# A decoder block on one core: which engine splits the weights of the last gate, and when

**Profile.** One profiled execution on the slowest core, in us unless ns is written; L12 is line 12 of the kernel. 1 busy time (PEld: TensorE's weight loads), 2 busy tenths in 40 slices (PEclk: granted clock), 3 DMA queues, 4 the chain that ended last, 5 costly groups with the idle time before them and its releaser, 6 DMA issues.

```text
span 1232.3 us, 16188 instructions
## 1 busy us (share of the span) xinstructions
PE 1095.6 (89%) x6806; PEld 524.2 (43%) x6806; DVE 345.8 (28%) x586; ACT 190.2 (15%) x350; POOL 122.5 (10%) x57
## 2 busy tenths in 40 slices
PE   7965899999999988889888988988988898988987
PEld 6964688643334333333333333333333333333336
DVE  3999656661111111111111111111111111111136
ACT  4422344021101000000010000000010000010033
POOL 3784332010000000000000000000000000000022
PEclk8987889999999999999999999999999999999999
DMA  9831114849999999999999999999999999999960
GB/s 299 256 102 69 69 69 162 354 182 419 425 428 429 428 429 428 428 430 427 428 430 428 428 429 429 428 429 429 429 428 428 430 427 428 430 429 426 428 263 35
DMA packets 52674, 439.66 MB, mean 357 GB/s; under 512 B 5003, under 2 KB 23971, under 8 KB 27556
## 3 DMA queue, kind: packets, MB, share of 16 engines
q1 hardware_dynamic: 52356, 438.19, 85.6%
q10 hardware_dynamic: 288, 1.05, 0.2%
HBM read 438.17 MB, written 1.05 MB: 356 GB/s over the span
## 4 chain that ended last, share of the span: by engine, by line
DMA 51%; PE 35%; DVE 11%; issue 1%; ACT 1%; SPq 0%; POOL 0%; POOLq 0%; DVEq 0%
DMA ring_low<-in_w_up 50%; PE bank L353 16%; DVE reg_d L1280 6%; PE bank L374 5%; PE bank L698 3%; PE bank L817 2%; PE bank L797 2%; PE bank L384 1%; PE bank L320 1%; DVE reg_f L1317 1%; PE bank L964 1%; DMA reg_c<-in_conv_w 1%; PE bank L728 1%; PE bank L727 1%; DVE reg_d L1270 0%
## 5 line engine op out<-in xcount | busy, mean ns | idle before, releaser
L353 PE MATMUL bank<-ring_low,wide 128*64 128x512 f32 x2016 | 455.3, 596 | 58.7 <-DMA ring_low<-in_w_up 54.1
L353 PEld LDWEIGHTS bank<-ring_low,wide 128*64 128x64 f32 x2016 | 137.9, 136 | 357.0 <-issue 235.8
L374 PE MATMUL bank<-ring_high,wide 128*64 128x512 f32 x1024 | 226.8, 595 | 21.3 <-ACT wide L442 21.3
L419 DVE TENSOR_SCALAR wide<-bank 128x512 f32<-128x512 f32 x32 | 22.1, 692 | 463.9 <-PE bank L353 463.9
L374 PEld LDWEIGHTS bank<-ring_high,wide 128*64 128x64 f32 x1024 | 70.7, 137 | 155.9 <-issue 127.9
L147 POOL TENSOR_TENSOR ring_parts<-ring_low,ring_parts 128x1024 fp32r<-128x1024 f32 (+1 forms) x4 | 13.4, 3385 | 926.4 <-ACT ring_parts L1169 926.4
L423 DVE TENSOR_SCALAR wide<-bank 128x512 f32<-128x512 f32 x32 | 22.1, 692 | 225.0 <-PE bank L353 225.0
L1280 DVE SCALAR_TENSOR_TENSOR reg_d<-reg_d,params 128x256 f32<-128x256 f32 x120 | 74.1, 693 | 0.0
L698 PE MATMUL bank<-x_parts_r,w_parts_a 128*128 128x256 f32 x480 | 64.2, 297 | 10.9 <-POOL w_parts_a L121 10.9
L121 POOL TENSOR_TENSOR w_parts_a<-ring_low,w_parts_a 128x2048 fp32r<-128x2048 f32 x10 | 62.7, 6278 | 60.7 <-ACT w_parts_a L1016 60.7
L698 PEld LDWEIGHTS bank<-x_parts_r,w_parts_a 128*128 128x128 f32 x480 | 62.5, 205 | 12.3 <-issue 12.3
(11 more groups left out here) (235 smaller groups left out, 788.7 us busy)
## 6 DMA issues: line engine op xcount, KB each, us to landing
ring_high<-in_w_down SPq DMA_DIRECT2D x64, 2048.0 KB, 21.8
ring_low<-in_w_up SPq DMA_DIRECT2D x64, 2048.0 KB, 25.6
ring_low<-in_w_gate SPq DMA_DIRECT2D x62, 2048.0 KB, 24.4
ring_low<-in_w_in SPq DMA_DIRECT2D x18, 1024.0 KB, 9.5
wide<-in_w_o SPq DMA_DIRECT2D x2, 2048.0 KB, 7.6
ring_low<-in_w_ple_gate SPq DMA_DIRECT2D x4, 1024.0 KB, 17.2
ring_low<-in_w_attn_out SPq DMA_DIRECT2D x1, 2048.0 KB, 7.5
ring_low<-in_w_conv_out SPq DMA_DIRECT2D x1, 2048.0 KB, 7.5
```

Of the source, the lines that this page charges most:

```text
L353: last = nc.tensor.matmul(dst[n * 64:(n + 1) * 64, :], xT[:, GROUP * c + kk, :], at[:, col + n * HALF:col + (n + 1) * HALF], start=False, ...
L374: last = nc.tensor.matmul(bank_y[n * 64:(n + 1) * 64, :], hT[:, k % 4, (k // 4) * 64:(k // 4 + 1) * 64], ring_slot(slot)[:, kk * D + n * H ...
L419: nc.vector.tensor_scalar(g_clip, bank_g[:, :], SWIGLU_LIMIT, None, ALU.min).then_inc(s["gclip_ready"], 1)
```

**Old kernel.**

| | us |
|---|---|
| time, median of 3 runs | 1232.5 (1230.41 to 1233.03) |
| the profiled execution, its own time | 1234.03 |
| its span | 1232.3 |
| PE busy | 1095.6 (89%) |
| DVE busy | 345.8 (28%) |
| ACT busy | 190.2 (15%) |
| POOL busy | 122.5 (10%) |
| chain that ended last: DMA / PE / DVE | 51% / 35% / 11% |
| granted TensorE clock: mean; 1197.4 to 1200.5 us; 1203.6 to 1206.0 us | 0.975; 1.00; 0.52 of full speed |

**Task.**

```python
h = h + (sigmoid(g_a) * A + sigmoid(g_c) * C) @ w_o
h = h + moe_ffn(rmsnorm(h), ...)          # top 4 of 32 experts, clamped SwiGLU
pg = sigmoid(rmsnorm(h, norm_ple) @ w_ple_gate)
h = h + pg * (p @ w_ple_proj)
out = rmsnorm(h, norm_final)
```

**Modification.** ScalarE takes the branch before the last expert's output instead of after it. On the side that is taken it makes the high parts of chunks 0 and 1, once these have landed and the up weights of the last expert have been used, and then the output (`act_y`); the high part of chunk 2 comes ahead of the first rows' high parts. VectorE makes all four low parts, each as one operation of 128 x 2048: those of chunks 0 and 1 ahead of the first tile's `add_experts`, those of 2 and 3 behind the second tile's. GpSimd makes none. TensorE waits for one semaphore in place of two.

```diff
-        def gate_low(eng, ops, c, tiles, done):
-            eng.wait_ge(s["pg_high"], c + 1)
-            cols = slice(tiles[0] * D, (tiles[-1] + 1) * D)
-            ops.tensor_tensor(gate_part(c, 1)[:, cols], ring_low[:, c, cols], gate_part(c, 0)[:, cols],
-                              ALU.subtract).then_inc(s[done], 1)
+        def gate_low(dve, c):
+            dve.wait_ge(s["pg_high"], c + 1)
+            nc.vector.tensor_tensor(gate_part(c, 1), ring_low[:, c, :], gate_part(c, 0),
+                                    ALU.subtract).then_inc(s["pg_low"], 1)
...
-        def overflow(eng, body, end=None):
+        def overflow(eng, body, end=None, begin=None, otherwise=None):
             eng.wait_ge(s["flag_ready"], 1)
             n = eng.value_load(flag[0:1, 0:1], min_val=0, max_val=T)
             with eng.If(n > SLOTS):
+                if begin:
+                    begin()
...
             with eng.Else():
-                pass
+                if otherwise:
+                    otherwise()
...
# gpsimd
-            for c in range(PLE_CHUNKS):
-                gate_low(pool, nc.gpsimd, c, (0,) if c else (0, 1), "pg_low_p")
...
# tensor
-                pe.wait_ge(s["pg_low_p"], k // 2 + 1)
-                if k >= 2:
-                    pe.wait_ge(s["pg_low_v"], k // 2)
+                pe.wait_ge(s["pg_low"], k // 2 + 1)
...
# scalar, last_one()
-                act_y(act, E - 1, 1)
...
-            overflow(act, further)
             def gate_high(c):
                 act.wait_ge(pgate_dma[c], 16)
+                if not c:
+                    act.wait_ge(s["chunk_used"], (E - 1) * RING + 2 * PER_MAT)
                 nc.scalar.activation(gate_part(c, 0), ring_low[:, c, :], ACT.Copy).then_inc(s["pg_high"], 1)
+            def first_gates():
+                gate_high(0)
+                gate_high(1)
+            def gates_and_last():
+                first_gates()
+                act_y(act, E - 1, 1)
+            overflow(act, further, end=first_gates, begin=lambda: act_y(act, E - 1, 1), otherwise=gates_and_last)
...
-            gate_high(0)
-            gate_high(1)
+            gate_high(2)
             rows_high(0)
             rows_high(1)
-            gate_high(2)
             act.wait_ge(s["tail_h"], 2)
             square(0, tok_tmp[:, 0, :])
             gate_high(3)
...
# vector
+            gate_low(dve, 0)
+            gate_low(dve, 1)
             add_experts(0, "tile_combined", 1)
...
             add_experts(1, "combined", E)
-            for c in range(1, PLE_CHUNKS):
-                gate_low(dve, nc.vector, c, (1,), "pg_low_v")
+            gate_low(dve, 2)
+            gate_low(dve, 3)
```

More of the change, by code:

```diff
@@ L279, in build_block @@
         pgate_dma = [sem(f"pgate_dma{n}") for n in range(PLE_CHUNKS)]
-        names = """attn_high out_high out_low_p out_low_v silu_out conv_high pg_high pg_low_p pg_low_v x_high x_low w_high w_low_v w_low_p consts params_turned params_ready sumsq mean_sq rstd normed x_turned hnT_ready
+        names = """attn_high out_high out_low_p out_low_v silu_out conv_high pg_high pg_low x_high x_low w_high w_low_v w_low_p consts params_turned params_ready sumsq mean_sq rstd normed x_turned hnT_ready
             block_done block_out forget_done f_neg f_exp f_ln f_steps cum_steps cum_q_ready z_ready
```

**Estimate beforehand.** Experts are bound by weight transfers, but the changed stage by TensorE's gate product, which lacks low parts. Removing a 3.12 us gap and 1.59 us of slow matmuls gives 4.7 us, so 1227.8 us, range 1225.8 to 1230.2.

**Outcome.** The kernel needs nearly the same time, 0.29% less.

The changed kernel took 1228.68 us (median of 8 runs, 1227.31 to 1230.10), the kernel before 1232.24 us (median of 8, 1230.27 to 1235.54): 3.56 us less, ratio 0.9971 with a 95% interval of 0.9958 to 0.9984.

The account below looks back on a forecast made before the run.

Parts of the forecast that it names:

- Work taken from GpSimd is worth nothing by itself.: Low parts moved from GpSimd to VectorE: no gain from this alone; VectorE's new work fits under the gate product.
- Early splitting: Chunks 0 and 1 split before the first rows are ready, low parts ending near 1190.5 us; chunks 2 and 3 by about 1204.
- 3.12 us of gap and 1.59 us of slow matmuls: TensorE's gate product: the wait for chunk 1 goes, and the slow twelve matmuls run like the first; together 4.7 us.
- the forecast's smaller case: TensorE's clock falls despite the change; 3.1 us of the gain would remain.
- The slower case: High parts wait for all transfers, last output 5 us late, low parts delay the rows: about 1234.5 us; chance of slower 0.03.

**Why the prediction was right on the time and not on the reason.**

The forecast was 1227.8 us, from a gain of 4.7 us; 1228.68 us and 3.56 us were measured. Its range of 1225.8 to 1230.2 us holds the time. The gate's weights come in four chunks; the forecast was that TensorE would no longer wait for chunk 1's low part because ScalarE and VectorE split chunks 0 and 1 earlier.

**Main cause of the gain.** In the kernel before, GpSimd's low parts ran beside VectorE's, and VectorE's subtractions took far longer while they did (the pair that makes the low parts of the first tile's rows 3.68 us against 1.29 us undisturbed); that brought the second half of chunk 1 late, and TensorE stood idle for 3.12 us in the middle of its product. The change takes that overlap away. Three kernels show it. With the high parts left as late as before, but all low parts on VectorE, the time was 1228.25 us, the whole gain. With early high parts and GpSimd's low parts kept, it was 1229.27 us, again nearly the whole gain, as GpSimd was through with chunks 0 to 2 before VectorE's low parts of the rows began (these took 1.29 us instead of 3.68). And with work for GpSimd that nobody reads added to the first of these, VectorE's low part of a chunk went from 2.28 to 4.41 us and the time from 1228.25 to 1237.22 us.

The overlap accounts for the whole gap. In the kernel before it cost the rows' pair 2.39 us (3.68 - 1.29) and VectorE's half of chunk 1 0.98 us (2.19 - 1.21). That half ended at 1203.46 us; 3.37 us sooner, at about 1200.1 us by this estimate, it would have been ready before TensorE was through with chunk 0 (1200.49 us), with VectorE's order as it was. GpSimd's own half of chunk 1 was done at 1199.61 us and held nobody up. The traces also show the kind of delay: each delayed subtraction of VectorE ended a fixed time after the subtraction of GpSimd beside it, 0.54 to 0.55 us for 128 x 512 (0.69 us undisturbed), 1.08 to 1.09 us for 128 x 1024 (1.21) and 2.14 to 2.15 us for 128 x 2048 (2.28). So it waited for GpSimd's to end, rather than running at a lower rate beside it.

The Trainium skill, on the page "GPSIMD Engine Reference", section "Specifications", says that GpSimd's interfaces to SBUF are shared with VectorE and are contended for by VectorE instructions with two inputs in SBUF. This trace agrees: the subtractions that are delayed have both inputs there, while VectorE's operations of 128 x 512 with one input in TensorE's result banks (PSUM) kept their 0.67 to 0.69 us beside GpSimd.

**"Work taken from GpSimd is worth nothing by itself."** This step failed. The prediction looked at GpSimd's busy time, which is off the chain, and at the same time used the slow 3.68 us of the rows' low parts as a row that would shorten; it did not join the two. Taking GpSimd off, with the high parts no earlier, was worth the full gain (1228.25 us).

**Early splitting.** The schedule came out as forecast: high parts from 1182.85 us, low parts of chunks 0 and 1 done at 1189.58 us (forecast near 1190.5), 2.29 us for each (forecast 2.4), the rows' low parts 1.47 us (forecast about 1.3), chunks 2 and 3 split at 1203.47 us (forecast about 1204). But it was one of two sufficient ways to the gain: enough by itself (1229.27 us with GpSimd's low parts kept), and not needed (1228.25 us without it). That it is more than a way round the overlap shows in the changed kernel with GpSimd's unread work laid beside the rows again: there the rows' pair took 5.64 us, and TensorE still did its first 24 matmuls in one piece; the time, 1230.74 us, cannot be told from that of either kernel.

**The size: 3.12 us of gap and 1.59 us of slow matmuls.** From the first matmul of the product to its last group 4.86 us went, close to the 4.7 us forecast. The term that was missed lies ahead of the product. There the stretch from the last output to the first gate matmul, taken as unchanged, grew from 8.19 to 9.92 us: the idle time ahead of the first tile's turn (its transposing on TensorE) went from 2.29 to 2.77 us, and the turn and the filler matmuls behind it from 3.17 to 4.42 us, at a granted clock of 0.80 and 0.59 instead of 1.00. So 3.13 us were left in the traces, and the forecast's smaller case ("were the clock to fall all the same, 3.1 us would remain") agrees with them by luck: the clock fell at another place than thought, where it cost 1.25 us, and the longer idle time cost 0.48 us. The profiled execution, 1229.87 us at a mean clock of 0.973, also is one of the slower ones: the four of the eight with a mean of 0.973 or 0.974 took 1228.49 to 1230.10 us, the four with 0.975 or 0.976 took 1227.31 to 1228.69 us. Where the clock fell in the others is not shown.

**What that idle time is.** It is TensorE's branch for experts with over 64 rows. Without the branch on TensorE the changed kernel took 1225.85 us, the turn started 2.84 us sooner after the last expert's output, and in the profiled execution the clock stayed at 1.00. The Trainium skill, on the page "Runtime: NRT & Kernel Launch", section "Instruction fetch mechanics", says that branching breaks the sequential prefetch of instructions; the traces agree. In each of the six kernels that have the branch, a 16 KB transfer on the queue for instructions starts as the idle stretch begins; in the two without it, that transfer is gone. It took 0.96 us in the three kernels with late high parts (whose idle time is 2.27 to 2.30 us) and 1.06 to 1.41 us in the three with early ones (2.68 to 2.77 us). In the changed kernel it also started 0.3 us after TensorE's last matmul had ended, in the five others 0.1 us before. In all six the next matmul started 1.41 us after its end, to within 0.01 us. What these 1.41 us are, and why the transfer is slower or later with early high parts, stays open. The same branch taken out of the kernel before left the stretch from the last expert's output to the last 96 matmuls of the product at 19.60 us, as its low parts were late anyway.

**The slower case** (transfers landing near 1190.5 us, the last output held back by 5 us, about 1234.5 us) did not come: chunk 1's high part started at 1185.34 us, and the last output started 1.01 us after ScalarE had become free, on TensorE's product and not on the high parts.

What stays open is why the clock fell behind the idle stretch in some profiles and not in others. It fell there after 2.77 us idle in the changed kernel, 2.27 us with late high parts and 2.74 us in the kernel with added work and early high parts; it did not after 2.29 us in the kernel before, 2.30 us with added work and late high parts, and 2.68 us with early high parts and GpSimd on. So the length of the gap does not decide it. The Trainium skill, on the page "TensorE: Matmul & The Clock Gate", Part 1, says that under sustained matmuls the moment at which the clock rises differs from run to run. Whether that holds for a fall is shown by no run here, since each profile is of another kernel.

**What to carry to other kernels.**

When an operation of one engine has very different durations in one trace (here 1.29 and 3.68 us for the same pair of subtractions), look at what runs beside it before judging the other engine's work as free: idle capacity on GpSimd was not free, as its subtractions held up VectorE's on the path. And once a late input is brought early, the next cost behind it shows, here a branch that had been hidden: compare the stretch ahead of the repaired wait too before adding up a gain. Undo each half of a two-part change alone; here either half was enough.

**What the runs showed of the hardware that was not expected.**

- VectorE's subtraction of 128 x 2048 with both inputs in SBUF: 2.28 to 2.29 us alone, 4.41 and 4.47 us with GpSimd subtracting at the same time. The rows' pair of 128 x 512: 1.29 to 1.47 us alone, up to 5.64 us beside GpSimd. The two engines took turns: each delayed operation of VectorE ended its own undisturbed time, less 0.12 to 0.15 us, after GpSimd's had ended. It went both ways: in the kernel with added work and late high parts a subtraction of GpSimd took 3.86 us instead of 2.36 and ended 2.22 us after VectorE's.
- A branch whose body is not run held TensorE's next matmul back by 2.84 us in the changed kernel and by 2.36 us in the kernel before (from the last expert's output to the turn, with the branch and without). A transfer of 16 KB of instructions lay in that stretch. On ScalarE, in the kernel before, the same branch lay between the last output and the first high part, with 0.29 us of idle time.
